# Regrouping what is inserted between projection tiles in the attention rounds of a hybrid decoder layer

**Profiler page.** One profiled execution on the slowest core, in us unless ns is written; L12 is line 12 of the kernel. 1 busy time (PEld: TensorE's weight loads), 2 busy tenths in 40 slices (PEclk: granted clock), 3 DMA queues, 4 the chain that ended last, 5 costly groups with the idle time before them and its releaser, 6 DMA issues.

```text
span 2029.0 us, 26899 instructions
## 1 busy us (share of the span) xinstructions
PE 2010.4 (99%) x9980; PEld 1691.8 (83%) x9980; DVE 1416.0 (70%) x2042; ACT 889.3 (44%) x1497; POOL 187.6 (9%) x278
## 2 busy tenths in 40 slices
PE   9999999999999999999999999999999999999998
PEld 7988898889889887888888888887788888888886
DVE  5685578558746967777778767676667668667667
ACT  5433543443354336545446554445333334433333
POOL 1042113203320320000000000000000000000001
PEclk9999999999999999999999999999999999999999
DMA  7133412522251333676856556678956578756572
GB/s 280 54 103 131 145 63 73 193 84 84 94 200 66 103 111 98 146 185 159 181 151 144 141 150 161 168 196 216 380 206 253 204 303 314 295 207 252 205 290 83
DMA packets 101806, 348.64 MB, mean 172 GB/s; under 512 B 10251, under 2 KB 12204, under 8 KB 84268
## 3 DMA queue, kind: packets, MB, share of 16 engines
q1 hardware_dynamic: 99372, 338.53, 52.2%
q10 hardware_dynamic: 2304, 8.39, 1.1%
HBM read 270.21 MB, written 76.68 MB: 171 GB/s over the span
## 4 chain that ended last, share of the span: by engine, by line
PE 93%; DMA 3%; DVE 2%; ACT 1%; issue 1%; SPq 0%; POOLq 0%; ACTq 0%; POOL 0%; DVEq 0%
PE bank L2093 29%; PE bank L2095 28%; PE bank L2094 28%; PE bank L2190 1%; PE bank L2218 1%; DMA d_raw<-in_wdn 1%; PE bank L2266 1%; PE bank L2247 1%; PE bank L2269 1%; DMA wraw<-in_wup 1%; PE bank L2309 1%; PE bank L2233 1%; PE bank L2274 1%; PE bank L2204 1%; DVE hT_lo L1404 1%
## 5 line engine op out<-in xcount | busy, mean ns | idle before, releaser
L2093 PE MATMUL bank<-h_hi,w_lo 128*128 128x512 f32 x912 | 356.0, 390 | 3.2 <-ACT tA L1123 1.8
L2095 PE MATMUL bank<-h_hi,w_hi 128*128 128x512 f32 x912 | 354.9, 389 | 0.0
L2094 PE MATMUL bank<-h_lo,w_hi 128*128 128x512 f32 x912 | 354.9, 389 | 0.0
L2093 PE MATMUL bank<-d_hi,u_lo 128*128 128x512 f32 x896 | 349.0, 390 | 3.3 <-DVE d_lo L1964 3.3
L2094 PE MATMUL bank<-d_lo,u_hi 128*128 128x512 f32 x896 | 348.6, 389 | 0.0
L2095 PE MATMUL bank<-d_hi,u_hi 128*128 128x512 f32 x896 | 348.6, 389 | 0.0
L1272 ACT ACTIVATE u_hi<-u_raw 128x1024 fp32r<-128x1024 f32 x112 | 118.5, 1058 | 332.7 <-PE bank L2095 318.3
L1964 DVE TENSOR_TENSOR u_lo<-u_raw,u_hi 128x1024 fp32r<-128x1024 f32 x112 | 136.9, 1223 | 179.5 <-ACT u_hi L1272 179.5
L2093 PE MATMUL bank<-ring_hi,hT_lo 128*128 128x384 f32 (+1 forms) x672 | 241.3, 359 | 0.0
L2095 PE MATMUL bank<-ring_hi,hT_hi 128*128 128x384 f32 (+1 forms) x672 | 234.1, 348 | 0.0
L2094 PE MATMUL bank<-ring_lo,hT_hi 128*128 128x384 f32 (+1 forms) x672 | 233.8, 348 | 0.0
(11 more groups left out here) (210 smaller groups left out, 3104.9 us busy)
## 6 DMA issues: line engine op xcount, KB each, us to landing
u_raw<-u_dram SPq DMA_DIRECT2D x56, 1024.0 KB, 4.8
d_raw<-in_wdn SPq DMA_DIRECT2D x56, 1024.0 KB, 6.9
stage<-in_wmix SPq DMA_DIRECT2D x108, 512.0 KB, 4.4
u_dram<-ur SPq DMA_DIRECT2D x32, 1280.0 KB, 9.6
wraw<-in_wup SPq DMA_DIRECT2D x128, 256.0 KB, 3.9
e_raw<-in_wdn SPq DMA_DIRECT2D x24, 1024.0 KB, 8.9
xq<-in_x SPq DMA_DIRECT2D x16, 512.0 KB, 3.6
x_dram<-xq ACTq DMA_DIRECT2D x16, 512.0 KB, 3.3
```

Of the source, the lines that this page charges most:

```text
L2093: pe.matmul(dst, al, bh, start=(first and k == 0), stop=False, skip_group_check=chain)
L2094: pe.matmul(dst, ah, bl, start=False, stop=False, skip_group_check=chain)
L2095: last = pe.matmul(dst, ah, bh, start=False, stop=(final and k == n - 1), skip_group_check=chain)
```

**Old kernel.**

- median of 3 runs: 2030.81 us (2030.38 to 2030.96)
- the profiled execution, its own time: 2030.85 us
- its span, first to last instruction: 2029.0 us
- TensorE busy: 2010.4 us, 99% of the span
- VectorE busy: 1416.0 us, 70%
- ScalarE busy: 889.3 us, 44%
- GpSimd busy: 187.6 us, 9%
- granted TensorE clock, mean: 0.999 of full speed

**Task.**

```python
h = rms_norm(x, norm_g)
z = h @ w_in
qa, ka, va, qr, kr, vr, gr, up = jnp.split(z, SPLIT_POINTS, axis=-1)
ya = sliding_window_attention(qa, ka, va, sinks, rel_bias)
yr = retention(qr, kr, vr, gr)
yp = pool_mixer(up, pool_w, pool_scale)
x = x + jnp.concatenate([ya, yr, yp], axis=-1) @ w_out
x = x + jnp.square(jax.nn.relu(rms_norm(x, mlp_norm_g) @ w_up)) @ w_down
```

**Change tried.** Only TensorE's order inside the eight rounds is edited. In round 0 the scores of round 2 stay between the two tiles. Otherwise nothing is left between the two tiles of a round: behind the second tile come, in one group, `att_out` (rounds 2, 4 and 6), the transposes of this round, and the scores of the round three ahead. The lists of the other engines, the DMAs, the buffers and the semaphores stay as they are, and so does the number of instructions.

```diff
                 for i in range(8):
                     proj_G(q, 2 * i)
+                    if i == 0:
+                        att_scores(q, 2)
+                    proj_G(q, 2 * i + 1)
                     if i in (2, 4, 6):
                         att_out(q, i // 2 - 1)
-                    if i < 6:
-                        att_scores(q, i + 2)
-                    proj_G(q, 2 * i + 1)
                     att_transposes(q, i)
+                    if i < 5:
+                        att_scores(q, i + 3)
                 proj_T(q, T_UP1)
```

**After the run.** Run time went up by 1.4%.

The changed kernel takes 2061.26 us, the median of four runs (2056.24 to 2062.31), against 2030.88 us for the kernel before on the same occasion (median of four). The ratio is 1.0137 with a 95% interval of 1.0124 to 1.0151: 1.4% slower, some 28 us in the ratio. The forecast was 2055, the range 2045 to 2062.

A forecast was written before the change was run, and what follows sets the result against it. TensorE, busy throughout the attention rounds, was taken as the bound. Per quarter, fewer turns (-0.21 - 0.11), waits in rounds 2 and 4 (2 x 1.98), round 7 (2.1) and first output tile (0.3) gave 6.04 us; times four, 2055 us, range 2045 to 2062.

The forecast's parts named there:

- What bounds it: Attention rounds: TensorE is busy throughout, so any microsecond of work or wait added there lengthens the run.
- Part 1: Rounds 0, 1, 3, 5 and 6: fewer turns between kinds of matmul, -0.3 us per quarter, between -0.6 and 0.
- part 2: Rounds 2 and 4: scores wait for VectorE's `score_half` behind `yA_low`, +1.98 us each, +4.0 per quarter.
- Part 3: Round 7: transposes wait 2.1 us (1.6 to 3.2) for `softmax(7)`; first output tile +0.3 us, per quarter.
- the prediction's two cases: VectorE's maximum before round 7's transposes: 1.08 us beside GpSimd's work, 0.55 us clear of it.
- the prediction's lower bound: Round 7's transposes: a wait of 1.6 us, if the maximum as well as the gates is clear of GpSimd.
- The sum: All terms: 6.04 us per quarter, +24.2 us over four, 2030.85 + 24.2 = 2055 us.
- the last paragraph of part 2: Rounds 2 and 4: no clock loss added for 2 us waits, as a 1.35 us feed-forward wait left clock 1.00.
- The rival: Clock: each of 12 waits is followed by one tile at half clock, 4.2 us more each, 2105 us; chance 0.03.
- Not slower: Attention rounds: the waits do not appear and only fewer turns remain, 2029.7 us; chance 0.04.
- Round 7 is covered: VectorE's stretch behind `yA_low(2)` shrinks under 8 us or is hidden, no round 7 wait, 2045.5 us; chance 0.08.
- Lateness runs on: Behind round 7, late VectorE work also holds retention and output tiles, 1 to 2 us more per quarter; chance 0.10.

The follow-up runs named there:

- third experiment: Changed kernel with VectorE's `yA_low` of rounds 2, 4 and 6 moved to the end of its round's list: ratio 1.0007, 2033.68 us.
- sixth: Changed kernel with VectorE's `yA_low` moved to the end of its round's list in rounds 2 and 4 only: ratio 1.0033, 2039.51 us.
- fourth: Changed kernel with `att_out` alone back between the two tiles of rounds 2, 4 and 6: ratio 1.0009, 2034.38 us.
- seventh: Changed kernel with `row_stats(i + 1)` of rounds 2 and 4 put ahead of `score_half` on VectorE: ratio 1.0245, 2083.53 us.
- fifth experiment: Kernel before with only `att_out` of rounds 2, 4 and 6 moved behind the second tile: ratio 1.0071, 2048.24 us.
- second experiment: Changed kernel with eight matmuls of a constant put into each of the 12 waits: ratio 1.0117, four runs from 2054.01 to 2056.74 us.
- second profile: Profile from repeating the changed kernel with no edit (ratio 1.0133, median 2058.64 us); the profiled run took 2059.71 us.

**Why the prediction was right, and where it fell short.**

**What bounds it** held: every wait that the change put on TensorE in the attention rounds came out in the time, and no later slack took it back: four times 6.1 us is 24.4 of the 25.4 us between the two profiled runs.

**Part 1, turns.** Too kind, and over the whole quarter not even right in sign. Rounds 0, 1, 3 and 5 take 10.80 + 9.72 + 9.74 + 8.69 = 38.95 us, the prediction had 38.83, before 39.04. The turn from transposes to scores, taken as 0.1, costs 0.17 (0.42 us from the start of the transposes to the scores, where a tile came 0.25 behind them). Round 6 takes 10.25 against the predicted 10.21. So in these five rounds grouping saves 0.15 us per quarter where 0.3 was predicted. Rounds 2 and 4, which the prediction put under part 2, lose it again: 11.31 us each in the third experiment, where the wait is gone, against 11.20. From the first matmul of round 0 to the first output tile that quarter takes 88.21 us against 88.10 before. The group by itself costs 0.1 us per quarter; next to the waits, that is nothing. One term of this part stands in no row: the 4.17 us of a second tile, in 4.30 + 4.17 = 8.47. Two such tiles take 264.57 - 256.14 = 8.43.

**Part 2, rounds 2 and 4.** Right to the row: scores 3.74 us behind `att_out`, as predicted, round 2 in 13.14 us where 13.18 was predicted. The third and sixth experiments show the cause: with `yA_low` behind `score_half` the eight waits are gone. The fourth shows that they need the late `att_out` as well.

**Part 3, round 7.** Right, and 0.2 us too high per quarter. The transposes come 331.13 - 320.82 = 10.31 us behind round 7's first matmul instead of 8.41, a wait of 1.90 where 2.1 was predicted. VectorE's stretch is 9.9 us long, from 321.16 to 331.07, where the prediction took 10.1; the gates did get clear of GpSimd, 1.02 us for the pair:

```profile
321.16 0.56 DVE L1474 TENSOR_TENSOR yA_lo<-bank,yA_hi 128x384 fp32r<-128x384 f32 x1 [2.33 <-ACT yA_hi L1025]
321.63 0.82 DVE L1442 TENSOR_TENSOR sc_odd<-sc_odd 128x384 f32<-128x384 f32 x1
...
323.36 1.02 DVE L1512 SCALAR_TENSOR_TENSOR zt<-thb,zt 128x384 f32<-128x384 f32 x2
...
330.39 0.68 DVE L1460 TENSOR_SCALAR sc_odd<-sc_odd,rinv 128x128 f32<-128x128 f32 x3
```

The maximum (L1442) takes 0.82 us, between the 1.08 and the 0.55 of the prediction's two cases, so it is still in part beside GpSimd. In the sixth and seventh experiments it is clear, 0.55 us, and the wait of round 7 is 1.6 us, the prediction's lower bound. But the clearance came in part from the wait in round 4, as the fifth experiment shows, and not from the later `att_out` alone, to which the prediction put it down; with `att_out` moved alone the gates are not clear and the wait is 2.49.

The first output tile waits 339.56 - 331.13 - 7.97 = 0.46 us, predicted 0.3.

**The sum.** Per quarter at full clock: -0.09 - 0.06 + 2 x 1.94 + 1.90 + 0.46 = 6.1 us, predicted 6.04. Four times that on the profiled 2030.85 is 2055.2.

**What fell short is the last paragraph of part 2**, "so I add nothing" for the clock. It rested on one row, a wait of 1.35 us that left the clock at 1.00, and priced a 2 us wait like it. The runs show that behind idle times of 1.76 us the clock falls in some cases, at about 1.5 us each: the two tiles of round 5 in the profiled first quarter take 10.02 us from 106.00 to 116.02, 8.45 in the second. The missing 6 us of the median are lost clock; for the runs without a profile that is read from the mean clock alone: 0.996 against 0.999 is 0.003 x 2059 = 6 us of full-speed work, give or take a microsecond or two for the rounding. That most of it fell behind the twelve waits is argued from the second experiment, where filling them kept the clock at 0.999 in all four runs; it is not shown run by run, and in the second profile one of the two stretches lay in the feed-forward part. The Trainium skill, TensorE: Matmul & The Clock Gate, section on the HAM clock gate, says that an idle TensorE returns to half clock and regains full clock when it is busy. The traces agree in kind: in the windows of the first quarter above, the clock is 0.51 behind an idle time of 1.76 us and 1.00 again after a stretch in which TensorE was busy throughout. The rival had the mechanism, but as an all-or-nothing case, twelve times 4.2 us, with a chance of 0.03. It should have been a term of the sum, from 0 up to twelve times one short stretch.

That the median lies inside the range is partly luck. The room above 2055 was left for a longer wait in round 7, up to 3.2 us, which did not come; the lost clock, which had no room, took its place. 2061.26 is 0.8 us below the upper end, and one of the four runs, 2062.31, lies above it.

**The other rivals.** "Not slower" fell on all twelve waits. "Round 7 is covered" fell: its stretch is 9.9 us, not under 8. "Lateness runs on" fell: from the first output tile of the first quarter to the first matmul of the second quarter's round 0 the changed kernel takes 245.34 - 144.97 = 100.37 us, the kernel before 237.74 - 137.30 = 100.44.

**What to carry to other kernels.**

When a piece moves later on the bounding engine, look up in every other engine's list what stands behind its consumer there: the price here was not the moved piece but an unrelated copy-out that had been put behind the consumer in program order. Moving one line on the other engine made the same order harmless (ratio 1.0007), and a further swap made it a gain of 0.13%. Count an idle time of 2 us on TensorE at more than its length, because the clock may fall behind it: here the medians of the changed kernel lay some 3 and 6 us above the 2055 of the waits alone.

**What the hardware showed that was not expected.**

Behind idle times of 1.76 us on TensorE the granted clock fell to half, in one of the twelve places in each of the two profiles of the changed kernel and not the same one; behind idle times of 3.25 us it fell in all eight places of the profiled run, in some of them while the engine was still waiting. In the feed-forward part it fell behind waits of 2.08 and 2.60 us in two profiles. Useless matmuls in the wait kept the clock at 0.999 in all four runs and delayed nothing. The order of two neighbouring pieces matters by about 0.1 us: scores behind transposes started 0.42 us after them, while transposes behind scores delayed the next tile by 0.31.
